# Landing places, in-place low parts and the order of small products in an expert stage

## The edit

The low part of a pair is written over the place where the pair landed; only the high part takes a second place, which may be any of the 14. Landing pairs take any free place in order, and a place is free again once TensorE has read it. The order of the work in `BETWEEN` is written out anew: of the eight gathers for the second pair of experts six are made between the downs of the first large expert, and the gathers, selection transposes and products with finished outputs of the other pairs are moved among the steps. Behind a small expert's ups the 16 identity transposes are taken out; both hidden transposes stand there, behind gathers or products that bring tokens back, and the first of them uses a bank of its own (`B_Y[1]`). Before the last small expert's downs two of the four products of its partner stand there as well. The 24 identity transposes ahead of a large expert stay.

```diff
+PLACES = [("raw", (n + RAW_SLOTS // 4) % (RAW_SLOTS // 2)) for n in range(RAW_SLOTS // 2)] + [
+    (kind, n) for kind in ("hi", "lo") for n in range(W_SLOTS // 2)]
+SPLITS_AHEAD = W_SLOTS // 2
 class Slots:
     def __init__(self):
...
+            for step in range(first, end):
+                while splits and splits[0] < step + SPLITS_AHEAD and (splits[0] < landing or step == first):
+                    at = next((at for at in free if at[0] == "hi"), None) if step == first else free[0] if free else None
...
+                    self.hi_at[u], self.hi_prior[u], self.hi_behind[u] = at, prior.get(at), step - 1
+                    prior[at] = u
+                while landing < end:
+                    usable = [at for at in free if landing < end - 6 or at[0] != "raw" or (at[1],) not in H_PAIRS]
...
+                    self.raw_at[landing], self.raw_prior[landing] = at, prior.get(at)
+                    prior[at] = landing
+                    landing += 1
+                free += [at for at in (self.hi_at.get(step), self.raw_at[step]) if at]
...
+put(0, 11, ("gate", 0, 0))
+put(0, 13, ("sel", 0, 0))
+put(1, GU_N + 5, *tokens(1, H0, L0))
+put(1, GU_N + 8, *tokens(1, H1, L1))
+put(1, GU_N + 11, *tokens(1, H2, L2))
+put(3, UPS_END, *tokens(1, H3, L3))
+put(4, 11, ("gate", 1, 0))
+put(4, 13, ("sel", 1, 0))
+put(5, 1, *back(0, 0, 1))
+put(5, UPS_END, *back(0, 2, 3))
+put(5, FIRST_DOWN + 2, *tokens(2, H0, L0))
+put(5, FIRST_DOWN + 6, *tokens(2, H1, L1))
+put(7, 11, *tokens(2, H2, L2))
+put(7, 13, *tokens(2, H3, L3))
+put(7, GU_N + 7, ("gate", 2, 0))
+put(7, GU_N + 9, ("sel", 2, 0))
+put(9, 1, *back(1, 0, 1))
+put(9, UPS_END, *back(1, 2, 3))
...
+put(11, FIRST_DOWN + 8, ("gate", 3, 0))
+put(11, FIRST_DOWN + 10, ("sel", 3, 0))
...
-        hidden_between(k, (k, GU_N - 1), (k, GU_N))
+        put(k, UPS_END, ("hidden", k, 0), ("hidden", k, 1))
-    BETWEEN[k, 11], BETWEEN[k, 13] = ("gate", p, 0), ("sel", p, 0)
-    if p:
-        for q, n in enumerate((1, 5, 7, 11)):
-            BETWEEN[k + 1, n] = ("back", p - 1, q)
-    if p < PAIRS_E - 1:
-        for i, at in enumerate(((2, 13), (2, 15), (3, 1), (3, 3), (3, 5), (3, 7), (3, 9), (3, 11)) if is_small(k + 2) else
-                              ((2, 13), (2, 15), (3, 1), (3, 5), (3, 7), (3, 11), (3, 13), (3, 15))):
-            BETWEEN[k + at[0], at[1]] = (("tokens_hi", "tokens_lo")[i // 4], p + 1, i % 4)
...
@@ the sync engine's wait before a load
                             prior = SLOTS.raw_prior[i // 2]
-                            elif prior[1]:
-                                sp.wait_ge(e_lo_made, SPLIT_OF[prior[0]] + 1)
-                            else:
-                                sp.wait_ge(e_used, 2 * prior[0] + 2)
+                            if prior is not None:
+                                sp.wait_ge(e_used, 2 * prior + 2)
...
@@ VectorE
-                dve.tensor_tensor(split_of(lo_slot, m), raw_of(2 * SPLITS[m], 2), split_of(hi_slot, m).bitcast(F32),
-                                  ALU.subtract).then_inc(e_lo_made, 1)
+                i = 2 * SPLITS[m]
+                dve.tensor_tensor(lo_of(i, 2), raw_of(i, 2), hi_of(i, 2).bitcast(F32), ALU.subtract).then_inc(e_lo_made, 1)
...
@@ TensorE
-                        if k % 2 and n == GU_N - 1:
-                            pe.wait_ge(y_lo_made, 2 * (EXPERTS * r + k // 2))
-                            keep_busy(B_Y[1], 16)
-                    if k == STEPS - 1 and GU_N + 4 <= n < GU_N + 8:
+                    if (k, n) == (STEPS - 1, UPS_END):
+                        pe.wait_ge(e_silu_made, silu_so_far(r, k))
+                        for q in range(2):
+                            bring_back(r, PAIRS_E - 1, q, B_BACK[q], 0, True)
+                    between(k, n)
+                    if k == STEPS - 1 and GU_N + 6 <= n < GU_N + 8:
                         q = n - GU_N - 4
                         bring_back(r, PAIRS_E - 1, q, B_BACK[q], 0, True)
-                    between(k, n)
```

More of the change, by code:

```diff
@@ new lines, in __init__ @@
+        self.raw_at, self.hi_at, self.raw_prior, self.hi_prior, self.hi_behind = {}, {}, {}, {}, {}
+        prior, pairs = {}, PER_ROUND // 2
+        for first in range(0, ROUNDS * pairs, pairs):
+            end = first + pairs
+            free, landing, splits = list(PLACES), first, [u for u in range(first, end) if not unsplit(2 * u)]
+            for step in range(first, end):
+                while splits and splits[0] < step + SPLITS_AHEAD and (splits[0] < landing or step == first):
+                    at = next((at for at in free if at[0] == "hi"), None) if step == first else free[0] if free else None
+                    if at is None:
+                        break
+                    u = splits.pop(0)
+                    free.remove(at)
+                    self.hi_at[u], self.hi_prior[u], self.hi_behind[u] = at, prior.get(at), step - 1
+                    prior[at] = u
+                while landing < end:
+                    usable = [at for at in free if landing < end - 6 or at[0] != "raw" or (at[1],) not in H_PAIRS]
+                    if not usable:
+                        break
+                    at = usable[0]
+                    free.remove(at)
+                    self.raw_at[landing], self.raw_prior[landing] = at, prior.get(at)
+                    prior[at] = landing
+                    landing += 1
+                free += [at for at in (self.hi_at.get(step), self.raw_at[step]) if at]
@@ L246 @@
 SLOTS = Slots()
-SPLITS = sorted(SLOTS.split_at)
+SPLITS = sorted(SLOTS.hi_at)
 SPLIT_OF = {u: m for m, u in enumerate(SPLITS)}
@@ L250 @@
 for u in SPLITS:
-    if SLOTS.split_behind[u] >= 2 * u // PER_ROUND * PER_ROUND:
-        SPLITS_BEHIND.setdefault(SLOTS.split_behind[u] // 2, []).append(SPLIT_OF[u])
+    if SLOTS.hi_behind[u] >= 2 * u // PER_ROUND * PER_ROUND // 2:
+        SPLITS_BEHIND.setdefault(SLOTS.hi_behind[u], []).append(SPLIT_OF[u])
 def h_slots_read(r, pairs):
-    return 2 * max(u for u in range(PER_ROUND * r // 2, PER_ROUND * (r + 1) // 2) if SLOTS.raw_at[u][0] == "raw" and SLOTS.raw_at[u][1] in pairs) + 2
+    return 2 * max(u for u in range(PER_ROUND * r // 2, PER_ROUND * (r + 1) // 2)
+                   if any(at and at[0] == "raw" and at[1] in pairs for at in (SLOTS.raw_at[u], SLOTS.hi_at.get(u)))) + 2
@@ L260, with put, back, tokens @@
 BETWEEN = {}
-def hidden_between(k, *at):
-    for q, n in enumerate(at):
-        BETWEEN[n] = ("hidden", k, q)
+def put(k, n, *what):
+    BETWEEN.setdefault((k, n), []).extend(what)
+def back(p, *quarters):
+    return [("back", p, q) for q in quarters]
+def tokens(p, *parts):
+    return [("tokens_" + kind, p, q) for kind, q in parts]
+UPS_END, FIRST_DOWN = GU_N - 1, GU_N
+H0, H1, H2, H3, L0, L1, L2, L3 = [(kind, q) for kind in ("hi", "lo") for q in range(4)]
+put(0, 11, ("gate", 0, 0))
+put(0, 13, ("sel", 0, 0))
@@ L269 @@
+put(9, UPS_END, *back(1, 2, 3))
+put(11, 3, *tokens(3, H0, L0))
+put(11, 9, *tokens(3, H1, L1))
+put(11, UPS_END, *tokens(3, H2, L2))
+put(11, FIRST_DOWN + 2, *tokens(3, H3, L3))
+put(11, FIRST_DOWN + 8, ("gate", 3, 0))
+put(11, FIRST_DOWN + 10, ("sel", 3, 0))
+put(13, 1, *back(2, 0))
+put(13, 5, *back(2, 1))
+put(13, 7, *back(2, 2))
+put(13, 11, *back(2, 3))
 for k in range(STEPS):
     if not is_small(k):
-        hidden_between(k, *(((k, GU_N + 2), (k, GU_N + 4)) if k % 2 else ((k + 1, 3), (k + 1, 9))))
+        for q, (at_k, n) in enumerate(((k, GU_N + 2), (k, GU_N + 4)) if k % 2 else ((k + 1, 3), (k + 1, 9))):
+            put(at_k, n, ("hidden", k, q))
@@ L272 @@
     elif k % 2:
-        hidden_between(k, (k, GU_N - 1), (k, GU_N))
-for p in range(PAIRS_E):
-    k = 4 * p
-    BETWEEN[k, 11], BETWEEN[k, 13] = ("gate", p, 0), ("sel", p, 0)
-    if p:
-        for q, n in enumerate((1, 5, 7, 11)):
-            BETWEEN[k + 1, n] = ("back", p - 1, q)
-    if p < PAIRS_E - 1:
-        for i, at in enumerate(((2, 13), (2, 15), (3, 1), (3, 3), (3, 5), (3, 7), (3, 9), (3, 11)) if is_small(k + 2) else
-                              ((2, 13), (2, 15), (3, 1), (3, 5), (3, 7), (3, 11), (3, 13), (3, 15))):
-            BETWEEN[k + at[0], at[1]] = (("tokens_hi", "tokens_lo")[i // 4], p + 1, i % 4)
@@ L284, with apart @@
-BETWEEN_ORDER = [BETWEEN[at] for at in IN_ORDER if at in BETWEEN]
+        put(k, UPS_END, ("hidden", k, 0), ("hidden", k, 1))
+def apart(what):
+    return what[0] == "hidden" and what[2] == 0 and is_small(what[1])
+BETWEEN_ORDER = [what for at in IN_ORDER for what in BETWEEN.get(at, ()) if not apart(what)]
 TURN = {what: i for i, what in enumerate(BETWEEN_ORDER)}
@@ L334, in build_trunk @@
         at[0] = (at[0] + ROW - 1) // ROW * ROW
-        raw, _, h_hi, h_lo = regions(
-            [("raw", [P, 2, 3, SLOT])],
+        raw, raw_r, _, h_hi, h_lo = regions(
+            [("raw", [P, 2, 3, SLOT])], [("raw_r", [P, 2, 3, SLOT], F32R)],
             [("raw_pad", [P, 2 * H_PAIRS[0][0], SLOT_W]), ("h_hi", [P, NT, D], F32R), ("h_lo", [P, NT, D], F32R)])
@@ L383, in build_trunk @@
```

(60 more changed lines are left out.)

## The program it belongs to

```python
S, D, F_EXPERT, N_EXPERTS, TOP_K = 256, 1024, 1792, 8, 2      # float32
logits = t @ w_router                          # t: (256, 1024), after rmsnorm
top_vals, top_idx = lax.top_k(logits, TOP_K)
gates = jnp.sum(one_hot(top_idx, N_EXPERTS) * softmax(top_vals)[..., None], axis=1)
out = 0
for e in range(N_EXPERTS):
    out += gates[:, e:e+1] * ((silu(t @ w_gate[e]) * (t @ w_up[e])) @ w_down[e])
h = h + out                                    # then the final rmsnorm
```

## Baseline

| what | before |
|---|---|
| median of three runs | 1120.54 us |
| profiled execution: its time, its span | 1122.59 us, 1120.7 us |
| TensorE busy (matmul), share of the span | 1100.4 us, 98% |
| VectorE, ScalarE busy | 639.2 us (57%), 527.9 us (47%) |
| moved by DMA | 294.95 MB, mean 263 GB/s |
| chain that ended last, by engine | PE 79%, DMA 17%, DVE 2%, issue 1% |

### Its profile

One profiled execution on the slowest core, in us unless ns is written; L12 is line 12 of the kernel. 1 busy time (PEld: TensorE's weight loads), 2 busy tenths in 40 slices (PEclk: granted clock), 3 DMA queues, 4 the chain that ended last, 5 costly groups with the idle time before them and its releaser, 6 DMA issues.

```text
span 1120.7 us, 15472 instructions
## 1 busy us (share of the span) xinstructions
PE 1100.4 (98%) x5523; PEld 826.2 (74%) x5523; DVE 639.2 (57%) x921; ACT 527.9 (47%) x713; POOL 39.5 (4%) x84
## 2 busy tenths in 40 slices
PE   9999999999999999999999999999989999999996
PEld 8888877888888888888877888844359843458842
DVE  6568877765455456468877689901138710148602
ACT  6545767454344345555757457610037510146412
POOL 3002000000000001002001000000000000000000
PEclk9999999999999999999999999999999999999998
DMA  9765533677655354655535649999999999999994
GB/s 325 272 162 176 182 113 124 196 254 272 191 184 186 116 190 135 219 134 188 178 105 172 195 146 332 387 395 418 417 418 411 340 405 419 417 418 416 320 415 184
DMA packets 135496, 294.95 MB, mean 263 GB/s; under 512 B 25486, under 2 KB 50156, under 8 KB 134908
## 3 DMA queue, kind: packets, MB, share of 16 engines
q1 hardware_dynamic: 134016, 288.23, 71.4%
q0 software_dynamic: 960, 5.28, 1.3%
q10 hardware_dynamic: 444, 0.47, 0.1%
HBM read 292.90 MB, written 1.05 MB: 262 GB/s over the span
## 4 chain that ended last, share of the span: by engine, by line
PE 79%; DMA 17%; DVE 2%; issue 1%; ACT 0%; SPq 0%; ACTq 0%; DVEq 0%
PE bank L1879 22%; PE bank L1881 22%; PE bank L1880 22%; DMA w_hi_raw<-in_moe_w_down 5%; DMA raw<-in_moe_w_gate 5%; DMA w_hi_more_raw<-in_moe_w_up 2%; DMA raw<-in_moe_w_down 2%; PE bank L2339 2%; PE bank L2131 2%; DMA w_hi_raw<-in_moe_w_up 2%; PE bank L1925 1%; PE bank L2368 1%; PE bank L2111 1%; PE bank L2119 1%; PE bank L2297 1%; DVE w_lo L1647 1%
## 5 line engine op out<-in xcount | busy, mean ns | idle before, releaser
L1291 DVE TENSOR_TENSOR w_lo<-raw,w_hi 128x1024 fp32r<-128x1024 f32 (+4 forms) x141 | 238.0, 1693 | 135.2 <-ACT w_hi L856 134.4
L856 ACT ACTIVATE w_hi<-raw 128x1024 fp32r<-128x1024 f32 (+5 forms) x141 | 201.5, 1431 | 144.1 <-PE bank L1881 144.1
L1879 PE MATMUL bank<-w_hi,aT_hi 128*128 128x512 f32 (+1 forms) x592 | 238.6, 403 | 0.3
L1881 PE MATMUL bank<-w_hi,aT_lo 128*128 128x512 f32 (+1 forms) x592 | 230.1, 389 | 0.0
L1880 PE MATMUL bank<-w_lo,aT_hi 128*128 128x512 f32 (+1 forms) x592 | 229.7, 388 | 0.0
L1647 DVE TENSOR_TENSOR w_lo<-raw,w_hi 128x1792 fp32r<-128x1792 f32 (+1 forms) x54 | 113.8, 2112 | 48.4 <-ACT w_hi L1105 47.7
L1881 PEld LDWEIGHTS bank<-w_hi,aT_lo 128*128 128x128 f32 x592 | 111.1, 188 | 22.5
L1879 PEld LDWEIGHTS bank<-w_hi,aT_hi 128*128 128x128 f32 x592 | 111.3, 188 | 22.1 <-issue 0.8
L1880 PEld LDWEIGHTS bank<-w_lo,aT_hi 128*128 128x128 f32 x592 | 111.4, 188 | 21.0
L1105 ACT ACTIVATE w_hi<-raw 128x1792 fp32r<-128x1792 f32 (+1 forms) x54 | 95.8, 1774 | 54.8 <-DMA raw<-in_moe_w_gate 26.3
L2339 PE MATMUL bank<-raw,x_small 128*64 128x448 f32 x320 | 64.2, 544 | 0.0
(11 more groups left out here) (339 smaller groups left out, 1631.0 us busy)
## 6 DMA issues: line engine op xcount, KB each, us to landing
raw<-in_moe_w_gate SPq DMA_DIRECT2D x96, 448.0 KB, 5.8
raw<-in_moe_w_up SPq DMA_DIRECT2D x80, 448.0 KB, 10.7
raw<-in_moe_w_down SPq DMA_DIRECT2D x62, 512.0 KB, 6.3
raw<-in_w_in SPq DMA_DIRECT2D x40, 768.0 KB, 4.4
raw<-in_dense_w_gate SPq DMA_DIRECT2D x22, 512.0 KB, 3.9
raw<-in_dense_w_up SPq DMA_DIRECT2D x22, 512.0 KB, 4.6
raw<-in_dense_w_down SPq DMA_DIRECT2D x11, 1024.0 KB, 5.0
raw<-in_w_in SPq DMA_DIRECT2D x20, 512.0 KB, 4.9
```

Source lines behind the costliest of these rows:

```text
L856: act.activation(dst, src, ACT.Copy).then_inc(hi_made[j], 1)
L1291: dve.tensor_tensor(dst, src, high, ALU.subtract).then_inc(lo_made[j], 1)
L1879: pe.matmul(dst, x_hi, b_hi, start=start, stop=False)
L1881: return pe.matmul(dst, x_lo, b_hi, start=False, stop=stop)
```

## Timing with the edit

The edit saved 0.88% of the run time.

| | before | after |
|---|---|---|
| median | 1121.07 us (4 runs, 1118.87 to 1123.61) | 1111.28 us (4 runs, 1110.46 to 1111.91) |
| ratio after to before | | 0.9912, 95% interval [0.9889, 0.9935] |
| profiled execution: time, span | 1122.59 us, 1120.7 us | 1110.74 us, 1108.9 us |

A forecast was written before the change was run, and what follows sets the result against it. The stage was taken to alternate between weights at 417 GB/s (small experts) and TensorE (large ones), with loads held back by low parts. Sum: -10 + 2 - 1.5 - 1.9 = -11.4, so 1109 us, between 1100 and 1118.

The forecast's parts named there:

- How much of the loss comes back: 10 us: First two large experts: transfers lose 8.8 and 6.0 us against 417 GB/s; two thirds expected back, 10 us.
- The gathers in the first large expert: 2 us charged: First large expert: six gathers of four matmuls enter, 4.0 us by busy time, 2 us of it charged.
- The third large expert, 1.5 us: Third large expert: it loses the gate and selection work of the last pair, a gain of about 1.5 us.
- the last small one, 1.9 us: Last small expert: its sixteen identities, the only ones on the path, go and real work fills the wait, 1.9 us gained.
- Off the path because TensorE ends that part.: Third large expert: its transfer loss of 6.6 us was not counted, because TensorE ends that part.
- The way to a slower time: Three large experts: TensorE behind gathers waiting for VectorE takes 5 us longer in each, loads gain little; about 1128 us; slower 0.07.

## Review

### Why the prediction was right in direction and nearly in size

The change was forecast to bring 11.4 us and brought 9.8 us. The largest single cause is that a load no longer waits for the low part of the pair six ahead of it: with that one wait put back into the changed kernel, the time rose from 1111.28 us (ratio to before 0.9912) to 1116.00 us (0.9951), a loss of 0.0039 x 1121 = 4.4 us. The rest is the new order of TensorE's work, which alone, on the old places, took 1115.81 us (0.9950), a gain of 5.6 us. With only the gathers, selection work and finished outputs moved, and the identities, the hidden transposes and the last expert's products where they were, the kernel took 1119.69 us (0.9981). So what was done behind the small experts' ups brings 0.0031 x 1121 = 3.5 us, of which the traces show 1.95 us in the last expert's end. It may be nearer 5 us: eight of the 13 runs of the kernel before in that comparison had a lower mean TensorE clock, and against the other five the moves alone bring only 0.4 us, where the whole order brings 5.5 us against such runs. This clock is a small part of the measured gain. Ten of twenty runs of the kernel before show it; against the mean of the other ten (1120.68 us) the change brings 9.4 us.

**What bounds the stage.** The prediction said that small experts wait for weights at 417 GB/s, that large ones keep TensorE busy, and that weights don't get far enough ahead during a large expert because loads wait for VectorE's low parts. The last two held: the queue's waits on low parts (79.3 and 29.2 us) became waits on TensorE (85.1 us), and the second large expert ran at 418 GB/s instead of 378. The first held only by a little. In the kernel before the two stretches of small experts last 99.8 and 98.8 us, and TensorE's waits for weights in them are 2.2 and 1.9 us, at their ends, for the first low part of the next large expert. With the new places alone they last 96.6 and 96.7 us, and TensorE waits for no weights there: by the profile its own work is the bound. (The row of the first such stretch before had TensorE busy for 93.4 of 95.0 us.) So weights and TensorE's work were some 2 to 3 us apart in each stretch.

**How much of the loss comes back: 10 us, the step that was too large.** It rested on transfers lost in the first two large experts, worth 8.8 and 6.0 us, of which two thirds were to return because the small experts behind end with the last landing. Together with the charge of 2 us for gathers it gave 8 us by the third large expert's start; the traces show 6.71 us, of which about 1.5 us is the slow start of one profiled execution of the kernel before, so 5.2 us. What earlier weights can give back ends where TensorE's own work becomes the bound. With the places alone that point was reached: the second large expert started 3.1 us earlier, not 5.9 (two thirds of 8.8), and the third 5.3 us earlier, the slow start left out. The new order added nothing to this (the third large expert starts at 990.97 us with it and at 990.92 us without it): it made the first large expert 4.3 us longer and the small ones behind it 3.7 us shorter. In the second large expert the whole loss of transfer came back (418 GB/s), yet the small ones behind it took only 1.8 us less (97.0 us). What the ten early pairs bring by themselves stays open: by 700 us 2.5 MB more than before had moved since 660 us, by 740 us 1.1 MB more, and the run with the wait put back lost this lead as well.

**The two halves overlap.** The places alone bring 6.4 us (1115.10 us), the order alone 5.7 us, both together 9.8 us. The clock is not the reason: only two of the seven runs of the kernel before in that comparison had a lower one, and against the mean of the other five (1121.29 us) the halves still bring 6.2 and 5.5 us. By the traces the overlap lies ahead of the third large expert, where the order gained about 2.1 us on the old places and nothing on the new ones. Either half alone lifted the second large expert's transfers from 378 to 406 GB/s; both together reached 418, near the highest rate in any row. That the halves overlap because either takes up the little that lay between weights and TensorE's work is read from traces, not tried by a run. The second large expert's row in the kernel before also showed a granted clock of 0.98, which the prediction passed over; it cost that execution 1.5 us.

**The gathers in the first large expert: 2 us charged.** About right. With these gathers made later, among the small experts behind, the first large expert ended 3.8 us earlier but the third started only 1.55 us earlier, and the median was 1109.44 us, with intervals that overlap.

**The third large expert, 1.5 us, and the last small one, 1.9 us.** In the traces 1.75 us went between the third large expert's start and the last small one's end of ups, as forecast. Behind the ups 2.63 us went, more than the identities' 1.9: putting all five sets of identities back cost 1.5 us by the medians (1112.82 us) and 1.74 us in the trace, 1.3 us of it behind the last ups, and the rest of the 2.63 us is the two products and the hidden transposes that moved into the wait. The other four sets cost 0.45 us by the third large expert's start: in the changed kernel TensorE waits for weights among the small experts, and the sets took the place of such waits.

**"Off the path because TensorE ends that part."** True for the changed kernel, whose chain ends with TensorE. It is not a property of the stage: with the order alone on the old places, TensorE's shorter end made the last expert wait for weights (a piece of 15.75 us of DMA ends the chain), and part of the third large expert's loss came onto the path. The two parts of the change need each other there.

**The way to a slower time**, gathers that wait for VectorE and lengthen every large expert by 5 us, showed once: the first large expert took 4.27 us longer, 1.4 us of it a wait for VectorE. The second and third became shorter, by 2.3 (1.5 us of it the clock) and 1.6 us.

**The size was partly luck.** By the third large expert's start 5.2 us came of the 8 that were forecast, while the parts behind it brought 4.4 us instead of 3.4; the sum looks closer than its largest term.

### What to carry to other kernels

Free a buffer by the instruction that reads it last, and look at what else stands between: a load that waits for a conversion six pairs ahead also waits for the two engines that make it, and everything behind it in the queue waits too. Where loads follow an engine's pace because buffers are full, work moved out of that engine's stretch may speed up the loads as well, so price the move and the buffers together: here their gains overlapped by about 2 us. Lost transfer is not lost time: first see how long the engine that uses the data waits. Here 14.8 us of transfer were lost in the first two large experts, TensorE waited 4.1 us behind them, and freeing the loads brought 5.3 us by the third before TensorE's own work was the bound. A granted clock below 1.00 in a row of the stretch is a term of the sum. Filler work is worth taking out only where its engine ends the path; four of five sets here cost 0.45 us together.

### What was not expected of the hardware

The profiled execution of the kernel before shows TensorE at half rate at the second large expert's start. Its timeline (start, length, instructions, idle before):

```profile
828.33 2.84 PE L1932 MATMUL bank<-ident 128*128 128x128 f32 x24
833.39 0.71 PE L1879 MATMUL bank<-w_hi,xT 128*128 128x448 f32 x1 [2.22 <-DVE w_lo L1647]
833.90 0.58 PE L1880 MATMUL bank<-w_lo,xT 128*128 128x448 f32 x1
834.27 0.57 PE L1881 MATMUL bank<-w_hi,xT 128*128 128x448 f32 x1
```

Windows of the kernel before, around the starts of the second and the third large expert:

```profile
832.00:837.00 5.00, 3.61 (x11) 3.26 (x12) 4.68 (x3) 4.54 (x4) 0.00 (x0) 0.66 1.03 420
994.00:999.00 5.00, 3.09 (x24) 2.78 (x23) 3.37 (x2) 4.01 (x3) 0.00 (x0) 1.00 1.03 416
```

Products follow each other at 0.37 us there and at 0.20 us afterwards, as at 1.2 instead of 2.4 GHz. The slow start cost about 1.5 us: this expert takes TensorE 65.5 us here and 64.0 us with the new places alone, where the same work runs at a clock of 1.00. TensorE had just been idle for 2.22 us; an idle time of 1.91 us ahead of the third large expert left the clock at 1.00. Only one execution with a lower mean clock (0.995) was profiled; the mean clocks of the timed runs suggest how often it happens. Of 20 runs of the kernel before whose mean granted clock the comparisons recorded, ten are at 0.994 to 0.996 and took 1122.80 us on average, ten at 0.997 or 0.998 took 1120.68 us (2.7 us apart among the 13 runs of one comparison, 1.7 us among the seven of the other). Of the 34 runs of the seven other kernels 33 are at 0.997 or 0.998 and one at 0.996. In the profiles of these seven the idle time ahead of a second or third large expert is at most 1.63 us. That the longer idle time is what drops the clock is argued from these traces, not tried by a run. The Trainium skill, "TensorE: Matmul & The Clock Gate", Part 1, says that activity releases the throttle and that its state depends on how busy TensorE has been; the trace agrees, the clock being 0.66 behind the longer idle time and 1.00 behind the shorter, in one execution.

Writing the low part over the place that its input landed in cost VectorE nothing: 2.29 us for 128x2048 into another place before, 2.28 to 2.29 us over its own input after. With more loads issued ahead, loads into raw places took longer from issue to landing (medians of 9.8 us instead of 5.8 for gates, 12.3 instead of 10.7 for ups), while the highest rate stayed at 417 to 418 GB/s: the longer time brought no rate.
